# A decoder layer on one core: conditioning slabs moved between stages, their sums in full, and the first LayerNorm shared by two engines

## The chip, the cores and the metric

The kernel runs on one core of one Trainium2 chip. A core has five engines with instruction queues of their own: PE (TensorE: matmuls, with PEld for its weight loads), DVE (VectorE), ACT (ScalarE), POOL (GpSimd) and SP (SyncE, which here only issues DMAs). They wait for each other on semaphores. The metric is the device time of one execution in microseconds (us); the median of the runs counts.

## What is computed

One inference step of a one-layer hybrid decoder, all in float32, for 256 prompt tokens of one sequence and 4 tokens of each of 8 running sequences (288 token columns). Cut to what matters:

```
m = SiLU(c) @ w_ada + b_ada -> shift1, scale1, gate1, shift2, scale2, gate2   # 9 rows (1 prompt, 8 samples), 2048 x 12288
h = x * (1 + scale1) + shift1
P = h @ w_in                                    # 2048 x 4352: RWKV columns, then MLA columns
o_r, S = rwkv7(P[:, :3520], state)              # 16 heads of 64: decays, per-token recurrence, group norm, gate
ctx = attend(q_lat, q_rope, latents, keys)      # 8 MLA heads; samples attend to a paged cache of 2048 positions
mixed = concat(o_r, rmsnorm(ctx @ w_uv)) @ w_out
x  = LN1(alpha * x + gate1 * mixed)
h2 = x * (1 + scale2) + shift2
x  = LN2(alpha * x + gate2 * (relu(h2 @ w_up)^2 @ w_down))      # d_ff = 8192
```

## The kernel before

Everything is kept transposed: a tile is 128 features (partitions) by 288 tokens, and the model width of 2048 is KT = 16 tiles. Weights stream from memory as slabs of 2 MB through a ring of four (`ring`, slab n goes to `ring[n % 4]`); SP issues their loads in order and waits before each that PE has released the slab that was in its place. For the large projections each weight slab is split by ACT (upper part) and DVE (lower part), and PE runs three products (upper x upper, upper x lower, lower x upper: lines 1318 to 1320 and 1336 to 1338) for every 128 x 128 block.

The stages, by the trace: the first conditioning slabs and the parameters (0 to 80 us); the projection w_in in two passes of 35 tiles each (`win_tile(0, t)` to 209.4, `win_tile(1, t)` to 327.3; pass 1 leaves partial sums, pass 2 adds the second half of the features); a gap with the LoRAs, the last tiles' work and conditioning slabs (to 372); four rounds over the RWKV heads, called pairs (`i` = 0 to 3), from 372.0, 436.0, 499.5 and 560.3 to 620.3, each of NCH = 4 chunks `c` of tokens; group norm and MLA query work (to 697); attention over the prompt and over the paged cache (to 835); w_out (to 954); the first LayerNorm (954 to 969), whose products overlap the first up-projection tiles (969 to 994); the feed-forward in four quarters (to 1793); the second LayerNorm.

**The conditioning product.** w_ada is 48 slabs of 2 MB. The nine rows of SiLU(c) are the stationary operand `cT` (32 columns, so PE works on strips of 128 rows x 32 columns, and the array holds four such strips). The first N_ADA = 16 slabs are *early*: `early_product(q)`, 16 matmuls of 256 columns (32 rows in the trace: each float32 matmul leaves two records). Slabs q = 8 to 15 lie in pass 1 of the projection, one after every fourth tile. Four make a *unit* u, whose sums ACT copies (`early_copy`), PE turns (`early_turn`, two transposes) and DVE adds to the bias and puts into `mod` (`early_add`). The other N_LATE = 32 slabs are *late*: 8 of them in the gap, and 6 in each pair. A late slab has four pieces (`late_piece`, 4 matmuls of 256 columns, 8 records), and two slabs make a *group*: ACT copies the bank (`late_copy`, 128 x 512), PE adds up the four strips and turns them in one step with a selection matrix (`group_turn` through `late_turn`, 4 matmuls, 8 records, line 1299), and DVE adds the bias (`late_add`, line 2154). In a pair the pieces are placed by hand: `fill(a, b)` issues pieces a to b - 1 of the pair's 24 at a place in the chunk loop where PE would else wait for another engine. SP loads the late slabs at line 553.

**The end of the pairs.** SP writes out the states of a pair with `states_out(i)` (8 DMAs at line 578 and one at 581). For the last pair it stands ahead of the load of `mla_w_uk` (line 606), for which PE waits in line 1700.

**Attention over the cache.** For m = 0 to 15 PE turns four pages of rope keys (`key_turn`, line 1787) and of latents (line 1801), and `key_scores` multiplies them with the queries: for each of two banks four rope-key products (64 rows x 32 columns, line 1815), then eight latent products (128 x 32, line 1819). POOL issues the loads of the keys (line 485).

**The first LayerNorm.** After the mean and 1/std of the columns (DVE, ends with the RECIPROCAL of line 2550), POOL subtracts the mean from each of 16 tiles (`centre`, line 815), DVE multiplies by 1/std (`scale_tile`, 2555) and, for every second tile, applies scale2 and shift2 to the sample columns (2565, 2566), ACT applies them to the prompt columns and makes the upper part (`high_part`), and DVE the lower part (`low_part`, 2059), for which PE's first up products wait (lines 1950 to 1952, three tiles of output at once). POOL then prepares alpha times the normed tile for the second residual (line 819), tile by tile as the lower parts come. After that POOL's queue holds the squares of the feed-forward (line 826: relu(h)^2 of each output tile), DVE splits these (lines 2016, 2017) and the weight slabs of the tiles from the fourth on (`split_weights`, lines 2484, 2485).

## Time and profile before

| | us |
|---|---|
| median of 3 runs | 1816.94 (1811.23, 1816.94, 1827.2) |
| the profiled execution | 1820.93 |
| its span in the profile | 1819.2 |
| PE busy in it | 1715.5 (94%) |
| DVE, ACT, POOL busy | 1064.8 (59%), 401.7 (22%), 347.3 (19%) |
| memory traffic | 333.70 MB, mean 183 GB/s |
| granted clock of PE, mean | 0.974 of 2.4 GHz |

The profile comes from one execution, whose span lies 1.7 us inside its own time. Every duration below is from it. PE is busy for 94% of the span, so time goes in two ways: work that PE does, and the places where it waits. PE's clock has two levels in the rows, 1.00 (2.4 GHz) and 0.50 (1.2 GHz); stretches at 0.50 follow places where PE had waited.

### The profile page before, as it was taken

How to read it: one execution, taken by the hardware profiler on the slowest of the kernel's cores; microseconds unless marked ns; L12 is line 12 of the kernel's file. 1: busy time of each engine (PE TensorE's matmuls, PEld its weight loads, DVE VectorE, ACT ScalarE, POOL GpSimd, SP SyncE). 2: the span in 40 equal slices, each digit the busy share in tenths (PEclk: the TensorE clock that was granted, in tenths of full speed). 3: DMA queues.
4: the chain of work that ended last, by engine and by line, in shares of the span. 5: the costliest groups of instructions: out<-in, count | busy, mean ns of one | idle time of the engine just before them, and what ended most of it. 6: DMA issues, size and time to landing. Idle time of an engine off the chain costs nothing.

```text
span 1819.2 us, 39372 instructions
## 1 busy us (share of the span) xinstructions
PE 1715.5 (94%) x16252; PEld 1525.8 (84%) x16252; DVE 1064.8 (59%) x1678; ACT 401.7 (22%) x801; POOL 347.3 (19%) x491
## 2 busy tenths in 40 slices
PE   4799999989999799998996999999999999999998
PEld 2599998766677466767996999999999999999997
DVE  0432566545455364447658776677666766666775
ACT  0233545433223224444433000000000000000001
POOL 0000011133333124524216210011000110011511
PEclk9899999999899899999997999999999999999999
DMA  9777843866765825554552645565555555455531
GB/s 360 273 276 279 289 157 130 291 225 215 267 192 190 273 75 150 173 167 148 182 150 66 198 144 185 147 177 158 168 161 164 164 161 175 150 163 162 180 99 53
DMA packets 259243, 333.70 MB, mean 183 GB/s; under 512 B 29922, under 2 KB 198402, under 8 KB 258378
## 3 DMA queue, kind: packets, MB, share of 16 engines
q1 hardware_dynamic: 255026, 324.28, 54.6%
q0 software_dynamic: 3072, 3.15, 0.6%
q10 hardware_dynamic: 978, 3.82, 0.6%
q8 instruction: 132, 2.16, 0.5%
q14 instruction: 35, 0.29, 0.1%
HBM read 323.65 MB, written 7.57 MB: 182 GB/s over the span
## 4 chain that ended last, share of the span: by engine, by line
PE 80%; issue 6%; DMA 5%; DVE 4%; ACT 2%; POOLq 2%; POOL 1%; SPq 0%; DVEq 0%; ACTq 0%
PE bank L1318 16%; PE bank L1320 16%; PE bank L1319 16%; DMA slab<-in_w_ada_dram 4%; PE bank L1336 3%; PE bank L1337 3%; PE bank L1338 3%; PE bank L1392 3%; PE bank L1286 2%; POOLq L482 1%; PE bank L1587 1%; PE bank L1715 1%; PE bank L1574 1%; PE bank L1719 1%; ACT arena_hi L902 1%
## 5 line engine op out<-in xcount | busy, mean ns | idle before, releaser
L1318 PE MATMUL bank<-arena_hi 128*128 128x288 f32 x2224 | 658.4, 296 | 3.5 <-issue 3.5
L1320 PE MATMUL bank<-arena_hi,slab_lo 128*128 128x288 f32 x2224 | 654.3, 294 | 0.0
L1318 PEld LDWEIGHTS bank<-arena_hi 128*128 128x128 f32 x2224 | 417.0, 188 | 4.1 <-issue 4.1
L1320 PEld LDWEIGHTS bank<-arena_hi,slab_lo 128*128 128x128 f32 x2224 | 419.0, 188 | 0.0
L1319 PE MATMUL bank<-hT_lo,arena_hi 128*128 128x288 f32 x1200 | 354.2, 295 | 0.0
L2485 DVE TENSOR_TENSOR slab_lo<-slab,arena_hi 128x2048 fp32r<-128x2048 f32 x127 | 312.8, 2463 | 4.4
L1319 PE MATMUL bank<-arena_hi 128*128 128x288 f32 x1024 | 302.1, 295 | 0.0
L2484 DVE CAST arena_hi<-slab 128x2048 fp32r<-128x2048 f32 x127 | 156.3, 1231 | 237.3 <-PE bank L1320 237.3
L1319 PEld LDWEIGHTS bank<-hT_lo,arena_hi 128*128 128x128 f32 x1200 | 225.5, 188 | 0.0
L1319 PEld LDWEIGHTS bank<-arena_hi 128*128 128x128 f32 x1024 | 192.3, 188 | 0.0
L826 POOL TENSOR_TENSOR arena<-arena 128x288 f32<-128x288 f32 x64 | 67.4, 1053 | 638.6 <-ACT arena L1221 637.8
L1336 PE MATMUL bank<-arena_hi 128*128 128x288 f32 (+2 forms) x560 | 167.6, 299 | 9.9 <-DVE slab_lo L2067 9.9
L1221 ACT ACTIVATE arena<-bank 128x288 f32<-128x288 f32 x64 | 26.4, 412 | 681.7 <-PE bank L1320 676.3
L1337 PE MATMUL bank<-hT_lo,arena_hi 128*128 128x288 f32 (+2 forms) x560 | 165.8, 296 | 0.0
L1338 PE MATMUL bank<-arena_hi,slab_lo 128*128 128x288 f32 (+2 forms) x560 | 165.1, 295 | 0.0
L2067 DVE TENSOR_TENSOR slab_lo<-slab,arena_hi 128x1024 fp32r<-128x1024 f32 (+2 forms) x70 | 83.4, 1195 | 112.0 <-ACT arena_hi L902 111.6
L1336 PEld LDWEIGHTS bank<-arena_hi 128*128 128x128 f32 (+2 forms) x560 | 104.6, 187 | 14.4 <-issue 13.9
L1337 PEld LDWEIGHTS bank<-hT_lo,arena_hi 128*128 128x128 f32 (+2 forms) x560 | 104.7, 187 | 0.1
L1338 PEld LDWEIGHTS bank<-arena_hi,slab_lo 128*128 128x128 f32 (+2 forms) x560 | 104.7, 187 | 0.0
L1392 PE MATMUL bank<-slab,arena 128*32 128x256 f32 x1024 | 75.1, 405 | 7.5 <-DMA slab<-in_w_ada_dram 6.8
L902 ACT ACTIVATE arena_hi<-slab 128x1024 fp32r<-128x1024 f32 (+2 forms) x70 | 71.3, 1024 | 24.2 <-DMA slab<-in_w_in_dram 23.9
L683 POOL COPY arena<-arena 128x1 f32 (+2 forms) x28 | 5.9, 209 | 290.4 <-DVE arena L2099 290.4
(405 smaller groups left out, 2268.0 us busy)
## 6 DMA issues: line engine op xcount, KB each, us to landing
slab<-in_w_ada_dram SPq DMA_DIRECT2D x48, 2048.0 KB, 9.4
slab<-in_w_up_dram SPq DMA_DIRECT2D x32, 2048.0 KB, 10.5
slab<-in_w_down_dram SPq DMA_DIRECT2D x32, 2048.0 KB, 8.3
slab<-in_w_in_dram SPq DMA_DIRECT2D x14, 2048.0 KB, 9.1
slab<-in_cache_latent_dram SPq DMA_DIRECT2D x128, 128.0 KB, 2.4
slab<-in_w_out_dram SPq DMA_DIRECT2D x8, 2048.0 KB, 8.7
slab<-in_w_in_dram SPq DMA_DIRECT2D x2, 1792.0 KB, 8.3
xT<-in_cache_krope_dram POOLq DMA_DIRECT2D x96, 32.0 KB, 2.5
```

The source lines that it names most:

```text
L826: pool.tensor_tensor(relu_sq[:, m % 2, :], relu[:, m % 2, :], relu[:, m % 2, :], ALU.mult).then_inc(up_f, 1)
L902: act.activation(win_hi[:, j % 4, :, 0:w], half_slab[n % RING][:, :, c0:c0 + w], ACT.Copy).then_inc(win_cast, 1)
L1318: pe.matmul(b[0:w, 0:NTOK], w_hi[:, k, 0:w], x_hi[:, k, :], start=(k == 0), stop=False)
L1319: pe.matmul(b[0:w, 0:NTOK], w_hi[:, k, 0:w], x_lo[:, k, :], start=False, stop=False)
L1320: mm = pe.matmul(b[0:w, 0:NTOK], w_lo[:, k, 0:w], x_hi[:, k, :], start=False, stop=(k == KT - 1))
L1336: pe.matmul(b, win_hi[:, j % 4, k, 0:w], h_hi[:, x, :], start=(k == 0), stop=False)
L1337: pe.matmul(b, win_hi[:, j % 4, k, 0:w], hT_lo[:, x, :], start=False, stop=False)
L1338: mm = pe.matmul(b, lo[:, k, c0:c0 + w], h_hi[:, x, :], start=False, stop=(k == 7))
L1392: mm = pe.matmul(b[g:g + 32, c], cT[:, 9 * kk:9 * kk + 32], half_slab[s][:, k, c], start=(kk < 4 and x % 2 == 0), stop=(kk >= KT - 4 and x ...
L2067: dve.tensor_tensor(half_lo[s][:, :, c0:c0 + w], half_slab[s][:, :, c0:c0 + w], win_hi[:, j % 4, :, 0:w].bitcast(F32), ALU.subtract).then_ ...
L2484: ch.link(dve.tensor_copy(hi, slab[s][:, :, c]))
L2485: dve.tensor_tensor(slab_lo[s][:, :, c], slab[s][:, :, c], hi.bitcast(F32), ALU.subtract).then_inc(w_split, 1)
```

## The change

Six edits, independent of each other:

1. **Eight slabs move.** N_ADA goes from 16 to 24 and N_LATE from 32 to 24. The eight slabs of gate1 become early ones, in units 4 and 5. SP loads them between the slabs of pass 2, PE takes one after every fourth tile of pass 2 (and two after tile 27). Each pair now has 4 late slabs (16 pieces) in place of 6.
2. **Late sums in full.** A late piece takes two k for all four groups of 128 columns: 8 matmuls of 128 columns instead of 4 of 256, each strip holding a whole sum. `late_copy` is 128 x 128, `late_turn` is one transpose, and the fills of a pair are all of one piece.
3. **The load of w_uk** is issued ahead of the last `states_out`.
4. **ACT** takes a square root of one element at the end of the last pair.
5. **`key_scores`** runs the rope keys for both banks first, then the latents.
6. **The first LayerNorm**: POOL centres, scales and modulates only the sample columns, four tiles at a time in four linked steps; DVE centres and scales the prompt columns and makes the lower parts. POOL's alpha step for all 16 tiles waits until all 16 lower parts are made.

The core of the diff:

```diff
-N_ADA, N_EARLY = 16, 4
-N_LATE = 32
-GAP_GROUPS, PAIR_GROUPS = 4, 3
+N_ADA, N_EARLY = 24, 6
+N_LATE = 24
+GAP_GROUPS, PAIR_GROUPS = 4, 2
...
-    return q if q < 8 else min(9 + 2 * (q - 8), 22)
+    return q if q < 8 else min(9 + 2 * (q - 8), 22) if q < 16 else min(26 + 2 * (q - 16), 39)
...
-    return 25 + i if half else 8 + 2 * i if i < 7 else 16 + i
+    return (25 + 2 * i if i < 7 else 33 + i) if half else 8 + 2 * i if i < 7 else 16 + i
...
+                if i < 7:
+                    load_early(16 + i)
+                if i == 6:
+                    load_early(23)
...
-            states_out(PAIRS - 1)
             s = WUK % RING
             wait_free(WUK)
             sp.wait_ge(e_t, 12 * PAIRS)
             sp.dma_start(ring[s][:, 0:2 * MH * NOPE].rearrange("p (k c) -> p k c", k=2),
                          a["mla_w_uk"][0].rearrange("(k p) h n -> p k (h n)", p=P)).then_inc(slab_in[s], 16)
+            states_out(PAIRS - 1)
...
-            def centre(base):
-                pool.wait_ge(ln_rstd, base // KT + 1)
-                for k in range(KT):
-                    pool.tensor_tensor(xT[:, k, :], xT[:, k, :], lnb[:, 2, :], ALU.subtract).then_inc(ln_cen, 1)
-            centre(0)
+            pool.wait_ge(ln_rstd, 1)
+            for k in range(0, KT, 4):
+                tiles = slice(k, k + 4)
+                xs = xT[:, tiles, NP_TOK:NTOK]
+                row = lambda r: lnb[:, r:r + 1, NP_TOK:NTOK].to_broadcast([P, 4, 32])
+                by_seq = lambda v: v[:, tiles, NP_TOK:NTOK].rearrange("p k (s t) -> p k s t", t=TS)
+                coef = lambda section: mod[:, section + k:section + k + 4, 1:9].rearrange("p k (s o) -> p k s o", o=1).to_broadcast([P, 4, NS, TS])
+                ch.link(pool.tensor_tensor(xs, xs, row(2), ALU.subtract))
+                ch.link(pool.tensor_tensor(xs, xs, row(3), ALU.mult))
+                ch.link(pool.tensor_tensor(by_seq(hT), by_seq(xT), coef(64), ALU.mult))
+                pool.tensor_tensor(by_seq(hT), by_seq(hT), coef(48), ALU.add).then_inc(h_sample, 4)
+            pool.wait_ge(h_split, 2 * KT)
             for k in range(KT):
-                pool.wait_ge(h_split, KT + k + 1)
                 pool.tensor_scalar(xT[:, k, :], xT[:, k, :], par[:, P + 64 + k:P + 65 + k], par[:, P + 80 + k:P + 81 + k],
...
+                if i + 1 == PAIRS:
+                    act.activation(gnv[0:1, 0, 0:1], eps[0:1, 0:1], ACT.Sqrt)
...
-                if k >= 2:
-                    high_part(1, k - 2, x_hi)
-            for k in (KT - 2, KT - 1):
-                high_part(1, k, x_hi)
+                if k != 1:
+                    high_part(1, max(k - 1, 0), x_hi)
...
+                if t == 16:
+                    early_turn(4)
+                if t % 4 == 3:
+                    early_product(16 + t // 4)
+            early_product(23)
...
+                pe.wait_ge(mod_ready, 5 + n)
...
-                s, c, ks = LATE_SLOTS[L % 2], slice(256 * (x % 2), 256 * (x % 2) + 256), range(4 * (x // 2), 4 * (x // 2) + 4)
+                s = LATE_SLOTS[L % 2]
                 if x == 0:
                     pe.wait_ge(slab_in[s], late_ready(L))
                     if L % 2 == 0:
                         pe.wait_ge(mod_ready, N_EARLY + L // 2)
-                for k in ks:
-                    g, kk = 32 * (k % 4), (L % 2) * (KT // 2) + k
-                    mm = pe.matmul(b[g:g + 32, c], cT[:, 9 * kk:9 * kk + 32], half_slab[s][:, k, c],
-                                   start=(kk < 4 and x % 2 == 0), stop=(kk >= KT - 4 and x % 2 == 1))
+                for k in (2 * x, 2 * x + 1):
+                    kk = (L % 2) * (KT // 2) + k
+                    for g in range(4):
+                        mm = pe.matmul(b[32 * g:32 * g + 32, 0:P], cT[:, 9 * kk:9 * kk + 32], half_slab[s][:, k, g * P:(g + 1) * P],
+                                       start=(kk == 0), stop=(kk == KT - 1))
                 if x == 3:
...
-                group_turn(b, 0, g % 2)
+                pe.transpose(b[:, 0:P], part[:, g % 2, 0:P], ident).then_inc(ada_sum, 1)
...
-                        fill(*((12, 14), (16, 18), (22, 24))[c - 1])
+                        fill(*((10, 11), (12, 13), (15, 16))[c - 1])
...
-                        fill(*((8, 10), (14, 16), (18, 20))[c])
+                        fill(*((8, 9), (11, 12), (13, 14))[c])
...
-                    if c in (1, 3):
-                        turn(1 + c // 2)
+                    if c == 3:
+                        turn(1)
...
-                        fill(10, 12)
+                        fill(9, 10)
...
-                        fill(20, 22)
+                        fill(14, 15)
...
+                if m >= 3 and m % 2:
+                    pe.wait_ge(sa_ctx_n, (m - 1) // 2)
+                for q in range(4):
+                    for e in range(2):
+                        pe.matmul(bank[5 + e][32 * q:32 * q + 32, 0:P], qrs[64 * e:64 * e + 64, seq[q]],
+                                  krS[64 * e:64 * e + 64, m % 2, q * P:(q + 1) * P], start=True, stop=False)
                 for e in range(2):
-                    b = bank[5 + e]
-                    if e and m >= 3 and m % 2:
-                        pe.wait_ge(sa_ctx_n, (m - 1) // 2)
-                    for q in range(4):
-                        pe.matmul(b[32 * q:32 * q + 32, 0:P], qrs[64 * e:64 * e + 64, seq[q]],
-                                  krS[64 * e:64 * e + 64, m % 2, q * P:(q + 1) * P], start=True, stop=False)
                     for r in range(2):
                         for q in range(4):
-                            mm = pe.matmul(b[32 * q:32 * q + 32, 0:P], qs[:, r, seq[q]], latS[:, m % 2, q, r * 256 + e * P:r * 256 + e * P + P],
+                            mm = pe.matmul(bank[5 + e][32 * q:32 * q + 32, 0:P], qs[:, r, seq[q]], latS[:, m % 2, q, r * 256 + e * P:r * 256 + e * P + P],
...
+            def centre(k):
+                dve.tensor_tensor(xT[:, k, 0:NP_TOK], xT[:, k, 0:NP_TOK], lnb[:, 2, 0:NP_TOK], ALU.subtract).then_inc(ln_cen, 1)
+
+            def scale_tile(k):
+                dve.wait_ge(ln_cen, k + 1)
+                dve.tensor_tensor(xT[:, k, 0:NP_TOK], xT[:, k, 0:NP_TOK], lnb[:, 3, 0:NP_TOK], ALU.mult).then_inc(ln_nrm, 1)
             norm(0)
             dve.wait_ge(tile_mm, KT)
-            for k in range(KT + 4):
+            centre(0)
+            for k in range(KT + 2):
+                if k + 1 < KT:
+                    centre(k + 1)
                 if k < KT:
-                    scale_tile(0, k)
-                if k < KT and k % 2:
-                    modulate(k - 1)
-                if k >= 4:
-                    low_part(1, k - 4, x_hi, h_split)
+                    scale_tile(k)
+                if k >= 2:
+                    low_part(1, k - 2, x_hi, h_split)
                 if k == 10:
                     weight_rest(KT + 3)
 
```

How the edits stand in the engines' programs, at the places that matter.

PE in the second chunk of the first pair, before (line 1392 is `late_piece`, 1299 the group turn, the others are the recurrence's products):

```order
L1392 MATMUL bank<-slab,arena 32x256 [waits slab_in0]
L1392 MATMUL bank<-slab,arena 32x256 x7
L1641 MATMUL bank<-arena,slab 64x64 [waits got_d]
L1641 MATMUL bank<-arena,slab 64x64 x3
L1601 MATMUL bank<-arena,slab 64x64 x4
L1392 MATMUL bank<-slab,arena 32x256 x8
L1650 MATMUL bank<-arena 64x64 [waits got_u]
L1650 MATMUL bank<-arena 64x64 x3
L1299 MATMUL bank<-const,arena 128x9 [waits ada_part]
L1299 MATMUL bank<-const,arena 128x9 x3
```

The same place now (1418 is `late_piece`, 1667 the product that was 1641, 1627 the one that was 1601, 1676 the one that was 1650):

```order
L1418 MATMUL bank<-slab,arena 32x128 x8
L1667 MATMUL bank<-arena,slab 64x64 [waits got_d]
L1667 MATMUL bank<-arena,slab 64x64 x3
L1627 MATMUL bank<-arena,slab 64x64 x4
L1418 MATMUL bank<-slab,arena 32x128 x8
L1676 MATMUL bank<-arena 64x64 [waits got_u]
L1676 MATMUL bank<-arena 64x64 x3
L1682 MATMUL bank<-slab,arena 64x64 x2
L1684 MATMUL bank<-xT,arena 64x64 x2
```

Two fills of 8 matmuls of 256 columns have become two of 8 matmuls of 128 columns, and the turn behind line 1650 is gone from this chunk.

SP's loads of pass 2, before (525 is `load_win`, 553 the late slabs), from the second slab of the pass on:

```order
L525 DMA slab<-in_w_in_dram 128x8x512 [waits ada_mm]
L525 DMA slab<-in_w_in_dram 128x8x512 [waits win_mm] x2
L539 DMA x_park<-xT 128x4608 [waits h_sample,h_prompt]
L525 DMA slab<-in_w_in_dram 128x8x512 [waits win_mm] x4
L525 DMA slab<-in_w_in_dram 128x8x320 [waits win_mm]
L553 DMA slab<-in_w_ada_dram 128x8x512 [waits win_mm] x2
L553 DMA slab<-in_w_ada_dram 128x8x512 [waits ada_mm] x2
```

And now (529 is `load_early`, 535 is `load_win`, 567 the late slabs):

```order
L535 DMA slab<-in_w_in_dram 128x8x512 [waits win_mm]
L529 DMA slab<-in_w_ada_dram 128x4x1024 [waits win_mm]
L535 DMA slab<-in_w_in_dram 128x8x512 [waits win_mm]
L529 DMA slab<-in_w_ada_dram 128x4x1024 [waits ada_mm]
L535 DMA slab<-in_w_in_dram 128x8x512 [waits win_mm]
L529 DMA slab<-in_w_ada_dram 128x4x1024 [waits ada_mm]
L553 DMA x_park<-xT 128x4608 [waits h_sample,h_prompt]
L535 DMA slab<-in_w_in_dram 128x8x512 [waits win_mm]
L529 DMA slab<-in_w_ada_dram 128x4x1024 [waits ada_mm]
L535 DMA slab<-in_w_in_dram 128x8x512 [waits win_mm]
L529 DMA slab<-in_w_ada_dram 128x4x1024 [waits ada_mm]
L535 DMA slab<-in_w_in_dram 128x8x512 [waits win_mm]
```

An early slab now stands behind each of the first seven slabs of w_in, so each of those takes the ring's next place.

POOL behind the first LayerNorm's sums, before (815 `centre`, 819 alpha, 826 the squares):

```order
L808 TENSOR_TENSOR arena<-arena,xT 128x288 [waits x_acc1,x_added] x15
L815 TENSOR_TENSOR xT<-xT,arena 128x288 [waits ln_rstd]
L815 TENSOR_TENSOR xT<-xT,arena 128x288 x15
L819 TENSOR_SCALAR xT<-xT,par 128x288 [waits h_split] x16
L826 TENSOR_TENSOR arena<-arena 128x288 [waits up_relu] x2
L826 TENSOR_TENSOR arena<-arena 128x288 [waits f_split,up_relu] x14
```

And now (833 to 836 the samples' four steps, here two of their four rounds, 839 alpha, 846 the squares):

```order
L822 TENSOR_TENSOR arena<-arena,xT 128x288 [waits x_acc1,x_added] x15
L833 TENSOR_TENSOR xT<-xT,arena 128x4x32 [waits ln_rstd]
L834 TENSOR_TENSOR xT<-xT,arena 128x4x32 [waits pool_step]
L835 TENSOR_TENSOR hT<-xT,mod 128x4x32 [waits pool_step]
L836 TENSOR_TENSOR hT<-hT,mod 128x4x32 [waits pool_step]
L833 TENSOR_TENSOR xT<-xT,arena 128x4x32
L834 TENSOR_TENSOR xT<-xT,arena 128x4x32 [waits pool_step]
L835 TENSOR_TENSOR hT<-xT,mod 128x4x32 [waits pool_step]
L836 TENSOR_TENSOR hT<-hT,mod 128x4x32 [waits pool_step]
L839 TENSOR_SCALAR xT<-xT,par 128x288 [waits h_split]
L839 TENSOR_SCALAR xT<-xT,par 128x288 x15
L846 TENSOR_TENSOR arena<-arena 128x288 [waits up_relu] x2
```

Before, the sixteen alpha steps each waited for one lower part (`h_split`); now the first waits for all of them, and the first squares stand behind the sixteenth.

## Rows read from the trace of the kernel before

**Rows 1.** The page: the chain that ended last, share by engine

```profile
PE 80%; issue 6%; DMA 5%; DVE 4%; ACT 2%; POOLq 2%; POOL 1%; SPq 0%; DVEq 0%; ACTq 0%
```

**Rows 2.** What PE waited for: engine, line, releaser, us in total, times, longest

```profile
PE bank L1950 <- DVE hT_lo L2059: 16.6, 3, 13.9
...
PE bank L1392 <- DMA slab<-in_w_ada_dram: 6.8, 6, 1.8
PE bank L1700 <- DMA slab<-in_mla_w_uk_dram: 5.9, 1, 5.9
...
PE bank L1355 <- ACT xT L948: 3.2, 1, 3.2
...
PE bank L1692 <- ACT arena L1077: 1.2, 1, 1.2
PE bank L1787 <- DMA xT<-in_cache_krope_dram: 1.1, 1, 1.1
```

**Rows 3.** Five stretches: length, then each engine's busy us (instructions), clock, DMA share, GB/s

```profile
124.25:139.01 14.76, 14.76 (x133) 13.67 (x136) 4.91 (x4) 5.43 (x8) 0.00 (x0) 1.00 0.77 285
253.37:303.28 49.91, 49.91 (x384) 49.67 (x383) 34.76 (x92) 22.93 (x32) 5.47 (x31) 1.00 0.44 150
266.55:279.72 13.17, 13.17 (x104) 13.17 (x103) 9.15 (x25) 5.97 (x9) 1.45 (x9) 1.00 0.31 107
306.37:309.78 3.41, 3.31 (x17) 2.40 (x18) 2.38 (x3) 3.41 (x7) 0.00 (x0) 0.50 0.00 0
435.99:499.51 63.52, 60.15 (x1138) 41.73 (x1141) 30.88 (x81) 18.30 (x48) 23.42 (x34) 0.92 0.65 219
```

**Rows 4.** Timeline of PE in the second pair: start, us, then line, operation, shapes, count

```profile
446.28 0.64 PE L1392 MATMUL bank<-slab,arena 128*32 128x256 f32 x8
...
492.65 1.07 PE L1392 MATMUL bank<-slab,arena 128*32 128x256 f32 x16
...
496.60 1.06 PE L1299 MATMUL bank<-const,arena 128*128 128x9 f32 x8
```

**Rows 5.** Timeline of PE in the cache part of attention

```profile
785.64 0.38 PE L1858 MATMUL bank<-const,arena 128*128 128x128 f32 x2
...
798.56 0.65 PE L1819 MATMUL bank<-arena 128*32 128x128 f32 x16
799.13 0.42 PE L1815 MATMUL bank<-arena,xT 64*32 64x128 f32 x8
```

**Rows 6.** Timeline of SP at the end of the last pair

```profile
620.78 5.25 SPq L578 DMA_DIRECT2D out_new_wkv_sample_dram<-slab  x8
...
626.79 0.55 SPq L606 DMA_DIRECT2D slab<-in_mla_w_uk_dram  x1
```

**Rows 7.** POOL's last issue of keys, from its timeline

```profile
797.25 0.54 POOL L485 DMA_DIRECT2D xT<-in_cache_krope_dram  x1 [0.17 <-issue]
```

**Rows 8.** Timeline of DVE in the first LayerNorm and behind it

```profile
960.23 1.90 DVE L2555 TENSOR_TENSOR xT<-xT,arena 128x288 f32<-128x288 f32 x2 [1.00 <-POOL xT L815]
...
973.69 0.45 DVE L2555 TENSOR_TENSOR xT<-xT,arena 128x288 f32<-128x288 f32 x1
...
994.49 0.76 DVE L2016 CAST arena_hi<-arena 128x288 fp32r<-128x288 f32 x1 [5.02 <-POOL arena L826]
...
998.04 2.29 DVE L2485 TENSOR_TENSOR slab_lo<-slab,arena_hi 128x2048 fp32r<-128x2048 f32 x1
```

**Rows 9.** Timeline of POOL in the same place

```profile
959.30 13.78 POOL L815 TENSOR_TENSOR xT<-xT,arena 128x288 f32<-128x288 f32 x16 [5.49 <-DVE arena L2550]
...
987.87 3.77 POOL L819 TENSOR_SCALAR xT<-xT,par 128x288 f32<-128x288 f32 x5 [0.54 <-DVE hT_lo L2059]
993.79 1.30 POOL L826 TENSOR_TENSOR arena<-arena 128x288 f32<-128x288 f32 x2 [2.16 <-ACT arena L1221]
```

**Rows 10.** Line 819 alone: durations in ns, least, median, most

```profile
L819 POOL TENSOR_SCALAR xT<-xT,par x16: 579/776/3132, 973.1 to 991.0; 128x288 f32<-128x288 f32 x16
```

**Rows 11.** PE at the first matmul of the fourth up tile, timeline

```profile
1000.48 0.37 PE L1318 MATMUL bank<-arena_hi 128*128 128x288 f32 x1
```

58 lines of the change are left out of this document (27 added, 31 removed).

## The prediction

> **What bounds the kernel now.** I read the page's chain first: PE holds 80% of the chain that ended last [rows 1]. So an edit pays in two ways only, by work taken from PE or by a wait of PE made shorter. Next the waits of PE: 13.9 us for the first lower part of the LayerNorm (16.6 in three waits), 6.8 us in six waits for late conditioning slabs, 5.9 for w_uk, 3.2 behind pass 2, 1.1 for keys [rows 2]. Then the windows, for what a product costs in each pass [rows 3], and the timelines of each edit's place. All sums are made against the profiled execution, 1820.9 us, which lies 0.22% over the median of 1816.9.
>
> **Slabs into pass 2.** In pass 1 four tiles and one product take 14.76 us with PE busy throughout. Sixteen tiles of pass 2 take 49.91 us, 12.5 per four. So a product costs 2.2 us between tiles. Seven at 2.2, the eighth, directly behind the seventh, at 1.8 (32 records, twice a fill of 16 at 1.07 [rows 4], less what they overlap), and two turns of two transposes at 0.2 (half of the row that ends at 0.38 [rows 5] and holds one) make 17.6 us. Against that: in pass 2 the loop between ACT and DVE takes 13.17 us for four tiles, slower than PE's 12.5 [rows 3]; PE runs ahead of it, and the lag comes out as the 3.2 us wait in line 1355 [rows 2], with 3.4 us at half clock behind it [rows 3], which costs 1.7. With 14.7 us of PE work per four tiles the loop no longer lags, and both go: -4.9. Transfers: four tiles now need two slabs, 4.2 MB, in 14.7 us, the 285 GB/s that pass 1 moves without a wait of PE [rows 3]; x_park (128 x 4608 numbers, 2.4 MB) comes on top once; at that rate it is 8.3 us of transfer, most of which the ring's four slabs take up, and I give it 0.7. The sum is +13.4; were a product between tiles worth 1.9, as the eighth one nearly is, it would be +11.3. I take **+12.6** (10.5 to 16; the upper end keeps the 3.2 us wait).
>
> **The pairs.** A fill of 8 matmuls of 256 columns (x16) takes 1.07 us, one of 4 (x8) 0.64 [rows 4]. The form of the new piece, 8 matmuls of 128 columns in 32-column strips, stands in attention: line 1819 takes 0.65, and the next starts 0.57 behind its start [rows 5]. So a new piece costs what an old one cost. A pair has 8 single and 8 double fills now, and 16 single ones afterwards: 8 x 0.43 = 3.4 us less. A turn by selection matrix takes 1.06 [rows 4], a transpose 0.38 [rows 5], 0.7 less. Three turns become two: 1.0 for the one that goes and 0.65 for each of the others, 2.3 in all. That is 5.7 us per pair, 23 for four. New waits, since removed fills had covered part of the chain through ACT and DVE: 0.3 per pair, an estimate without a row of its own, whose upper end is rival 1. Five of the six waits for slabs lie in pairs, 5.0 us; with four slabs in the time of six they go. Sum **-27** (-20 to -34). One slab wait, the longest with 1.8 us [rows 2], lies in the gap; its eight slabs stay, and I leave that wait as it is. The four turns there are 0.7 shorter each, of which the other engines' work hides a part: **-1.6** (-3 to 0).
>
> Here a rule speaks against the change. The Trainium skill, "TensorE: Matmul & The Clock Gate", section "Back-to-back issue gap", has a stream of weight loads and matmuls of 128 columns at about 81 ns per matmul. Its 8 x 81 ns would be 0.65 us a piece in place of 0.57, 7.7 us more for 96 late pieces, which is the milder form of rival 3.
>
> **w_uk.** SP's eight issues of the last states take 5.25 us, and the load of w_uk is issued at 626.79, 6.0 us after 620.78 [rows 6]. Ahead of them it is issued at about 621.1, and PE's wait of 5.9 [rows 2] shrinks to 0.2: **-5.7** (-5 to -6). Behind it stand the states' writes, for which only w_uv waits, needed much later. The square root in ACT sits where ACT has nothing due: 0. PE's one wait on ACT at that place is 1.2 us [rows 2]; if the table's load lay ahead of it, it would grow by about as much again, if the load was in that wait before, shrink by it. I keep 0 between them.
>
> **Keys first.** Each m loses a few switches between 64-row and 128-row strips, some 0.3 us for 16 m, 5 us if nothing followed. But POOL issues the keys without a pause until 797.25 [rows 7], the last ones land after 803, and PE waits for them already [rows 2]. Only what follows the last landing is shorter: 0.7, against which stands a longer wait, after which the clock may fall (0.8). **0** (-5 to +2).
>
> **LayerNorm.** Before: POOL's 16 centrings run from 959.30 to 973.08 [rows 9]; DVE's scalings take 0.95 each beside them and 0.45 alone [rows 8], and PE waits 13.9 us for the first lower part [rows 2], until 969. Now DVE centres and scales 256 columns itself (0.40 each, 256/288 of 0.45), lower part 0.45: 1.25 us a tile, more beside POOL's 16 small steps. First lower part at about 965; PE starts 2.4 to 4 us earlier. Its 144 first products (18.9 us at full clock, plus a half-clock start) end at about 988.5, the last lower part comes at 986.5, one more tile ends PE's ready work at 995.
>
> Then it stalls. The sixteen alpha steps start only now. Each takes at least 0.58 us [rows 10], 9.3 us in all: POOL is free at 995.8. Before, only five of them were left at 987.87, and POOL waited for the first square's input until 993.79 [rows 9]. In DVE's queue the splits of squares 0 and 1 stand ahead of the split of the fourth tile's weights: from 994.49, when square 0 was there, to 1000.33 [rows 8], just when PE came to that tile [rows 11]: 5.8 us. From a first square at 996.4 that gives 1002.3. So tile 4 starts 1.9 us later than before, although PE was ready at 995. Behind a wait of 7 us I expect half clock for one stretch of 3.4 us, as behind the 3.2 us wait [rows 3], which costs 1.7, and 1.0 for splits beside POOL's squares. I take **+4.6** (+2 to +9).
>
> A second rule bears here. The Trainium skill, "SBUF — State Buffer", section "Who interferes with whom", makes the port pair of DVE and GpSimd an exclusive lock, held for a whole instruction: 0.95 against 0.45 in rows 8 agrees, a DVE step waiting out one of POOL's. By it the alpha steps cost DVE nothing while DVE is idle, and would cost 0.5 us per operation in the splits if they lay beside them, 2 us more.
>
> **Sum.** 12.6 - 27 - 1.6 - 5.7 + 0 + 4.6 = -17.1. 1820.9 becomes 1803.8, and scaled to the median 1800 us, 0.94% below.
>
> **Rivals.**
> 1. *The pairs are bound by the chain through ACT and DVE.* Against: PE's longest waits there are 1.8 us, and only for slabs. For: DVE works on the same dependencies, and fills exist to cover them. If half of the 23 us comes back as waits on ACT and DVE, the sum is -5.6: 1811 us.
> 2. *The LayerNorm does not stall:* POOL's steps are done before square 0 is needed, because the last lower part is early. For that it would have to come at 981. Tile 4 would then start at 995: -5 instead of +4.6, in all -26.7: 1790. The opposite, alpha steps at the median of 0.78 and their neighbours contended, 16 x 1.0 instead of 9.3, gives +11, in all -10.4: 1806.5.
> 3. *Short matmuls cost more than half of long ones.* Line 1819 speaks against it, yet its operand is small and lies elsewhere. If a piece takes its full 0.65 [rows 5] with no overlap, +7.7: 1807.5. *This one ends on the other side:* if a matmul of 128 columns cost what one of 256 does (1.00 for 8), the 96 pieces would cost 41 us more, and the result would be 1841. It decides from 0.57 + 17.1/96 = 0.75 us a piece.
> 4. *Pass 2 runs out of slabs.* Twice the slabs pass the ring of four, and x_park lies between them. With a wait of 1.8 us (the longest of that kind) at each of eight slabs the sum is -2.7: 1814. Against it: pass 1 has the same load and no such wait.
> 5. *Keys first pays in full:* -5 more: 1795. POOL's issues speak against it.
>
> **How the numbers follow.** The forecast as it stands 0.42 (alone 1793 to 1807); rival 1 0.20; rival 2 without stall 0.12, with the longer one 0.08; rival 3 at 0.65 0.05, at 1.00 or near it 0.04; rival 4 0.06; rival 5 0.03. The range 1788 to 1814 leaves out the slower form of rival 3, the worst of rival 4 and the best of rival 2, some 2 in 10 with the tails. What a measurement of this kernel can tell from no change is about 1%, 1798.8 to 1835.1. Of the forecast's own 0.42 some 0.22 lies below 1798.8, since its parts are as likely to be too small; with rival 2 without stall, rival 5 and a little of the others this makes 0.42 for faster. Slower by over 1% is rival 3 at its end, and several of the upper ends together: 0.06. The rest, 0.52, is within 1%.
>
> **What would show it.** Pass 2: four tiles and a product in 14.7 us and no wait for the squares of the keys (line 1355 before); wrong if PE waits for slabs there. Pairs: 56 to 58 us for the second in place of 63.5 [rows 3]; pieces that step by 0.57; no waits for slabs; wrong if waits on ACT and DVE grow past 3 us a pair. w_uk: issued before 1 us has passed since the pair's last product, no wait over 1 us. Attention: the wait for keys grows by what key_scores saves. LayerNorm: PE's first product some 3 us earlier after the RECIPROCAL; the alpha steps in one piece of 9 to 10 us behind the last lower part; a wait of PE of about 7 us at the fourth up tile, on DVE's weight split. If that wait is missing, the forecast is too high by 9 us; if the pieces step by over 0.7, it is too low.

## The result, and the profile after

In twenty executions of each kernel on one chip the changed kernel took 1812.13 us in the median (1797.8 to 1846.4) and the kernel before 1819.12 us (1811.2 to 1827.2): a ratio of 0.9959 with a 95% interval of 0.994 to 0.9978, 0.4% faster where 0.94% was forecast. On another chip it was 0.9994 (0.9963 to 1.0026, run f4_changed_again below), so of a gain there nothing is seen. The ratios and their intervals here and below leave out executions more than 1.5% above the fastest of the same kernel (2 of the 20 here, 4 of 12 in run e4), while the medians hold all of them: by the medians alone the changed kernel is at 0.9962 and e4 at 0.9912. The profiled execution took 1815.25 us, its span is 1813.2.

The page of the changed kernel: busy time, the granted clock in 40 slices of 45 us, and the chain that ended last by engine.

```profile
PE 1708.0 (94%) x16908; PEld 1541.1 (85%) x16908; DVE 1057.3 (58%) x1678; ACT 396.8 (22%) x800; POOL 335.7 (19%) x491
...
PEclk7799999996898999999998999999999999999999
...
PE 85%; DMA 5%; DVE 4%; issue 3%; ACT 2%; POOL 1%; POOLq 0%; SPq 0%; DVEq 0%; ACTq 0%
```

Two things differ from the page of before. PE is less busy by 7.5 us, and it has 656 records more. And the clock has the digits 6 and 8 in the tenth and eleventh slice, 408 to 499 us, where the first two pairs lie. What PE waited for (us in total, times, longest), the answer to [rows 2]:

```profile
PE bank L1976 <- DVE hT_lo L2085: 9.2, 2, 8.7
PE bank L1337 <- DVE slab_lo L2515: 6.6, 1, 6.6
PE bank L1318 <- ACT arena L896: 5.7, 3, 3.3
PE bank L1667 <- ACT arena L1067: 4.3, 4, 2.4
PE bank L1600 <- issue: 3.5, 3, 2.6
...
PE bank L1418 <- issue: 3.3, 2, 2.8
PE bank L1613 <- issue: 2.2, 2, 1.1
...
PE bank L1418 <- DMA slab<-in_w_ada_dram: 1.8, 2, 1.2
...
PE bank L1726 <- DMA slab<-in_mla_w_uk_dram: 0.8, 1, 0.8
...
PE bank L1813 <- DMA xT<-in_cache_krope_dram: 0.5, 1, 0.5
```

The waits for slabs (L1418 <- DMA) went from 6.8 to 1.8 us, w_uk (L1726) from 5.9 to 0.8, the keys (L1813) from 1.1 to 0.5, the first lower part (L1976) from 16.6 to 9.2. New are 6.6 us on the weights' split (L1337), 5.7 us for ACT in `early_turn` (L1318), and waits put down to 'issue', in which no semaphore was outstanding.

Where the time went, stage by stage, from the first matmul of one stage to that of the next, in the one profiled execution of each kernel; the last stage ends with the last matmul. The half clock is the time in the stage at 1.2 GHz.

| stage | before us (half clock) | after us (half clock) | difference | forecast |
|---|---|---|---|---|
| start to pass 1 | 79.7 (5.4) | 76.9 (39.5) | -2.8 | |
| pass 2 | 117.5 (3.4) | 138.0 (3.4) | +20.4 | +12.6 |
| gap | 45.1 (0) | 43.3 (0) | -1.8 | -1.6 |
| four pairs | 249.5 (27) | 242.8 (61) | -6.7 | -27 |
| pairs' end to w_uk's product | 11.0 (8.7) | 4.8 (0) | -6.2 | -5.7 |
| from there to the first keys | 64.5 (11.8) | 60.7 (3.4) | -3.8 | 0 |
| keys | 117.3 (3.4) | 111.2 (3.4) | -6.1 | 0 |
| LayerNorm's wait | 15.3 (14.2) | 10.0 (8.6) | -5.3 | together |
| feed-forward to the end | 844.4 (8.1) | 850.1 (13.9) | +5.7 | +4.6 |
| the rest (pass 1, w_out) | | | +0.5 | 0 |

The sum is -6.1. The first row is no part of the change: in the traces of this study the start takes 74.9 to 80.1 us, whatever the kernel. Its half clocks can't be compared either: the clock rows of the trace before begin only at 64.0 us, those of the changed kernel at 16.9, and the mean clock of 0.974 before is too high for the same reason. Two stages missed the forecast upwards, by 7.8 and 20.3 us, and three fell below it, by 6.1, 4.2 and 3.8.

**The pairs.** Their windows, before and then after (length, each engine's busy us with instructions, clock, DMA share, GB/s):

```profile
372.00:435.90 63.90, 58.30 (x1135) 41.29 (x1134) 32.06 (x82) 18.93 (x47) 23.04 (x34) 0.95 0.70 236
435.90:499.40 63.50, 60.13 (x1135) 41.74 (x1134) 30.88 (x81) 18.28 (x48) 23.42 (x34) 0.92 0.65 219
499.40:560.20 60.80, 57.80 (x1139) 40.90 (x1137) 30.80 (x81) 18.57 (x48) 23.48 (x34) 0.96 0.69 230
560.20:621.50 61.30, 57.90 (x1136) 41.18 (x1135) 25.70 (x72) 17.10 (x45) 12.99 (x15) 0.95 0.64 216
```

```profile
387.90:457.10 69.20, 64.07 (x1181) 47.20 (x1180) 31.59 (x81) 17.94 (x46) 23.05 (x34) 0.75 0.54 176
457.10:516.30 59.20, 54.37 (x1179) 42.25 (x1178) 29.37 (x80) 17.20 (x47) 23.53 (x34) 0.91 0.48 152
516.30:575.00 58.70, 53.69 (x1180) 40.92 (x1181) 29.36 (x80) 17.10 (x48) 23.54 (x34) 0.91 0.51 165
575.00:630.70 55.70, 52.39 (x1176) 40.14 (x1177) 25.52 (x71) 17.14 (x46) 12.98 (x15) 0.94 0.50 165
423.10:460.70 37.60, 37.09 (x393) 25.12 (x393) 12.48 (x35) 6.47 (x19) 11.16 (x21) 0.50 0.45 157
```

The first pair became 5.3 us longer, the others 4.3, 2.1 and 5.6 shorter. The last row is one stretch of 37.6 us at half clock, most of it in the first pair; before, the longest in the pairs was 10.2 us. PE is busy for 37.09 us of it, so not every stretch at 0.50 goes with waits. And in the timeline of PE stand two idle stretches of 2.6 and 2.9 us that end for no semaphore:

```profile
484.74 1.13 PE L1600 MATMUL bank<-slab 64*64 64x64 f32 x25
488.46 0.69 PE L1600 MATMUL bank<-slab 64*64 64x64 f32 x7 [2.59 <-issue]
...
544.20 0.43 PE L1418 MATMUL bank<-slab,arena 128*32 128x128 f32 x8 [2.85 <-issue]
```

The queue that fetches instructions shows what was late. Three windows of the DMA view up to the first of these ends, 480.6 to 485.9, 485.9 to 487.1 and 487.1 to 488.5: share of the 16 DMA engines in 40 slices, then the queues with packets, MB and share.

```profile
DMA  0000000009865989879797999999999999999999
...
q1 hardware_dynamic: 679, 1.37, 76.3%
```

```profile
DMA  9999895999898959998989599989897999898999
...
q1 hardware_dynamic: 227, 0.46, 100.3%
q8 instruction: 1, 0.02, 5.6%
```

```profile
DMA  7999999997997767926140400101001010101001
...
q1 hardware_dynamic: 137, 0.25, 48.5%
```

For 5.3 us no instruction block came, and for the last 4 of them a slab took nearly all of the DMA engines; then one of 16 KB landed, at 487.1, and PE went on 1.4 us later. That pattern repeats: in all the traces here together there are 34 idle stretches of 1 us or more of this kind in the pairs, and each ends 1.2 to 1.6 us after such a block has landed.

What a new piece costs stands in PE's timeline (here one in the second pair, and what follows it):

```profile
473.34 0.65 PE L1418 MATMUL bank<-slab,arena 128*32 128x128 f32 x16
473.92 1.15 PE L1600 MATMUL bank<-slab 64*64 64x64 f32 x26
```

PE's next product starts 0.57 us behind the piece's start, as forecast.

**Pass 2.** PE's two long waits there, from its timeline:

```profile
270.79 0.44 PE L1318 MATMUL bank<-const,arena 128*128 128x128 f32 x2 [1.89 <-ACT arena L896]
...
320.55 0.58 PE L1318 MATMUL bank<-const,arena 128*128 128x128 f32 x2 [3.31 <-ACT arena L896]
```

Both are transposes of `early_turn`, waiting for ACT's copy of the sums, 5.2 us together. A window of four tiles and a product takes 14.7 us, as forecast. The second wait also brings the 3.4 us at half clock that stood behind line 1355 before.

**The LayerNorm.** POOL and DVE behind the lower parts, from their timelines:

```profile
976.62 9.09 POOL L839 TENSOR_SCALAR xT<-xT,par 128x288 f32<-128x288 f32 x16 [14.45 <-DVE hT_lo L2085]
985.67 1.29 POOL L846 TENSOR_TENSOR arena<-arena 128x288 f32<-128x288 f32 x2
...
957.14 0.63 DVE L2584 TENSOR_TENSOR xT<-xT,arena 128x256 f32<-128x256 f32 x1
...
986.37 0.75 DVE L2042 CAST arena_hi<-arena 128x288 fp32r<-128x288 f32 x1 [9.87 <-POOL arena L846]
...
989.91 2.64 DVE L2515 TENSOR_TENSOR slab_lo<-slab,arena_hi 128x2048 fp32r<-128x2048 f32 x1
```

The alpha steps run in one piece of 9.09 us behind the last lower part, the square waits for them, and the weights of the fourth tile are split at 992.5, after PE had waited 6.6 us. All of this is as forecast. But DVE was faster than forecast: its steps beside POOL took 0.63 (row 957.14) where I had let them nearly double, and once POOL was done a tile took 1.04 to 1.09 us instead of 1.25. So PE's first up product came 5.3 us earlier than before (forecast: 2.4 to 4), the last lower part was 29.2 us behind the LayerNorm's first matmul where the forecast had 32.6, and the fourth tile came 1.3 us earlier than before instead of 1.9 later.

### The profile page after: what moved, and what is told of

It is laid out like the page before. It is cut to its first block, busy times and chain, and to the rows that moved or that the text cites. A ratio compares the mean times of both kernels' runs of the same rounds, so it can differ in the third digit from the quotient of the medians.

```text
span 1813.2 us, 40684 instructions
## 1 busy us (share of the span) xinstructions
PE 1708.0 (94%) x16908; PEld 1541.1 (85%) x16908; DVE 1057.3 (58%) x1678; ACT 396.8 (22%) x800; POOL 335.7 (19%) x491
## 4 chain that ended last, share of the span: by engine, by line
PE 85%; DMA 5%; DVE 4%; issue 3%; ACT 2%; POOL 1%; POOLq 0%; SPq 0%; DVEq 0%; ACTq 0%
PE bank L1337 16%; PE bank L1339 16%; PE bank L1338 16%; PE bank L1355 4%; PE bank L1356 4%; PE bank L1357 4%; PE bank L1418 3%; DMA slab<-in_w_ada_dram 3%; PE bank L1308 2%; PE bank L1827 1%; DMA slab<-in_w_in_dram 1%; PE bank L1613 1%; PE bank L1600 1%; PE bank L1745 1%; PE bank L1741 1%
## 5 line engine op out<-in xcount | busy, mean ns | idle before, releaser
L1337 PE MATMUL bank<-arena_hi 128*128 128x288 f32 x2224 | 659.3, 296 | 10.1 <-DVE slab_lo L2515 6.6
L1337 PEld LDWEIGHTS bank<-arena_hi 128*128 128x128 f32 x2224 | 417.7, 188 | 10.7 <-issue 10.7
L1418 PE MATMUL bank<-slab,arena 128*32 128x128 f32 x1536 | 64.8, 302 | 5.1 <-issue 3.3
L1308 PE MATMUL bank<-slab,arena 128*32 128x256 f32 x768 | 52.4, 425 | 14.4 <-DMA slab<-in_w_ada_dram 14.0
## 6 DMA issues: line engine op xcount, KB each, us to landing
slab<-in_w_ada_dram SPq DMA_DIRECT2D x48, 2048.0 KB, 10.2
```

What stands on the lines that cost most here:

```text
L1308: mm = pe.matmul(b[32 * g:32 * g + 32, 0:256], cT[:, 9 * kk:9 * kk + 32], quad_slab[n % RING][:, k, 256 * g:256 * g + 256], start=(kk == 0 ...
L1337: pe.matmul(b[0:w, 0:NTOK], w_hi[:, k, 0:w], x_hi[:, k, :], start=(k == 0), stop=False)
L1418: mm = pe.matmul(b[32 * g:32 * g + 32, 0:P], cT[:, 9 * kk:9 * kk + 32], half_slab[s][:, k, g * P:(g + 1) * P], start=(kk == 0), stop=(kk = ...
```

## How the time depends on the clock

Each execution has its span and its mean granted clock c, and 2(1 - c) of the span is its time at half clock. Over 35 executions of the kernel before that time lies between 108 and 168 us, and the execution's time follows it with 0.38 us for each us (correlation 0.95). For the changed kernel it is 97 to 221 us in 20 executions and 0.36 per us (0.98). In the 17 sets of executions here the correlation is 0.90 to 0.99 in all but two (0.54 in e1, 0.43 in the kernel before beside g1 to g3), with 0.29 to 0.42 us for each us, but for e2. So two medians can be compared as they stand, and brought to the same half clock; the table gives both (130 us of half clock, 0.37 us per us). Each ratio is against the kernel before on the same chip; the column at 130 us also lets kernels of different chips stand side by side, as the kernel before is there within 0.8 us on its four chips.

| kernel | executions | median | half clock, median (range) | at 130 us | ratio to before (95%) |
|---|---|---|---|---|---|
| before (four chips) | 88 | 1817.9 to 1821.2 | 134 to 138 (101 to 168) | 1816.9 to 1817.7 | 1 |
| changed | 20 | 1812.1 | 132 (97 to 221) | 1811.1 | 0.9959 (0.994 to 0.9978) |
| f4 changed again | 12 | 1822.9 | 158 (104 to 194) | 1809.8 | 0.9994 (0.9963 to 1.0026) |
| e1 sums alone | 12 | 1818.9 | 125 (105 to 138) | 1820.7 | 0.9991 (0.9962 to 1.002) |
| e2 old sums | 12 | 1823.5 | 169 (115 to 682) | 1809.8 | 0.9992 (0.9957 to 1.0027) |
| e3 late turns | 12 | 1813.6 | 145 (104 to 233) | 1805.1 | 0.9933 (0.99 to 0.9966) |
| e4 alpha behind | 12 | 1804.6 | 131 (89 to 228) | 1804.5 | 0.9881 (0.9846 to 0.9915) |
| f1 three mends | 6 | 1803.1 | 139 (104 to 170) | 1799.8 | 0.99 (0.9858 to 0.9942) |
| f2 dense | 12 | 1816.7 | 118 (101 to 146) | 1821.7 | 0.999 (0.9962 to 1.0017) |
| f3 keys alone | 12 | 1822.8 | 146 (112 to 172) | 1816.3 | 1.001 (0.9983 to 1.0037) |
| g1 slabs stay | 6 | 1801.3 | 117 (100 to 148) | 1805.4 | 0.9885 (0.9844 to 0.9925) |
| g2 new sums | 6 | 1802.3 | 126 (82 to 181) | 1800.7 | 0.9851 (0.9804 to 0.9898) |
| g3 as f1 | 6 | 1801.2 | 142 (115 to 174) | 1799.8 | 0.9892 (0.9844 to 0.994) |
| h1 small loads | 10 | 1801.8 | 128 (79 to 163) | 1801.9 | 0.99 (0.9868 to 0.9932) |

At equal clock the change is worth 6 to 8 us on both chips (for the first one, whose set of the kernel before has no clocks on record, against the sets of the other chips). What differs between its two sets is the half clock, 132 and 158 us.

The column of half clocks holds a second finding. In the kernels with 24 pieces of work in each pair (before, e1, f2, f3, g1) no one of 130 executions had more than 172 us at half clock; of the 86 executions of the kernels with 16 pieces and full loads, 19 had more, up to 233 and once 682.

## The experiments

**e1: the new form of the sums alone, in the kernel before.**

```diff
-                for k in ks:
-                    g, kk = 32 * (k % 4), (L % 2) * (KT // 2) + k
-                    mm = pe.matmul(b[g:g + 32, c], cT[...], half_slab[s][:, k, c], ...)
+                for k in (2 * x, 2 * x + 1):
+                    for g in range(4):
+                        mm = pe.matmul(b[32 * g:32 * g + 32, 0:P], cT[...], half_slab[s][:, k, g * P:(g + 1) * P], ...)
```

> The kernel before with edit 2 alone: all 32 late slabs stay where they were, in the new form (8 matmuls of 128 columns a piece, one transpose a turn). Theory A (PE's clock: the pairs of the changed kernel run longer at half clock because the dense conditioning products were taken out of them): the products stay in the pairs here, so half clock in the pairs stays near the 34 us of before, idle put down to 'issue' stays near 2 us, and the cheaper turns (16 turns, 0.5 to 0.7 us each) make it 6 to 10 us faster than before. Theory B (the doubled number of matmul instructions outruns their delivery to PE): idle put down to 'issue' in the pairs grows from 2 us to 9 us or more, as in the changed kernel, and the kernel is no faster than before.

The waits of PE put down to 'issue' in the pairs are now these, in place of the 2.0 us of the kernel before:

```profile
PE bank L1393 <- issue: 3.2, 2, 2.9
PE bank L1588 <- issue: 2.6, 2, 1.4
PE bank L1575 <- issue: 2.1, 1, 2.1
...
PE bank L1484 <- issue: 0.8, 3, 0.3
...
PE bank L1548 <- issue: 0.5, 1, 0.5
```

Together 9.2 us. The pairs took 252.2 us against 249.5, in spite of the cheaper turns, with as little half clock (23.8 us) as before; PE's waits for slabs there also grew, from 5.0 to 8.2 us, so the stalls are not the whole of the loss. At equal clock the kernel is 3 us slower than before, in the medians 1.6 us faster, which is within the noise: no gain of 6 to 10 us is seen. Theory B gives the stalls, theory A the clock; both stand, for different parts.

**e2: the changed kernel with the old form.** The edit of e1 the other way round, with `late_copy`, `late_turn` and `late_add` as before.

> The changed kernel with the late form of before (4 matmuls of 256 columns a piece, partial sums, turn by selection matrix), all else as changed. Theory A: the pairs run at half clock as long as in the changed kernel (50 us or more between 388 and 631), and the 12 dearer turns make it 5 to 8 us slower than the changed kernel. Theory B: idle put down to 'issue' falls from 9 us to about 2, the pairs become some 7 us shorter for it, and the total is within 3 us of the changed kernel.

'Issue' in the pairs fell to 3.2 us and the pairs from 242.8 to 237.6 us, though the turns are dearer. At 130 us of half clock the kernel is level with the changed one (1809.8 and, in its two sets, 1811.1 and 1809.8), so what the cheap turns give, the stalls take. Half clock in the pairs stayed at 58 us, as theory A says. The four pairs in one window, the kernel before and then e2:

```profile
372.00:621.50 249.50, 234.14 (x4538) 165.10 (x4537) 119.44 (x316) 72.88 (x185) 82.93 (x117) 0.95 0.67 225
391.50:629.10 237.60, 227.15 (x4250) 160.46 (x4249) 114.57 (x312) 72.00 (x183) 83.24 (x117) 0.88 0.51 164
```

PE waited for 9.9 us there and for 14.8 in the kernel before, so more waiting is not what brought the lower clock. One of its executions took 1918 us, with 682 us at half clock (it lies off the line of 0.37, at about 0.19 per us).

**e3: turns and key sums later.**

```diff
-                if t == 16:
+                if t == 18:
                     early_turn(4)
...
-                if mt == 28:
+                if mt == 30:
                     early_turn(5)
-                if mt in (29, 31):
-                    kk_sums((mt - 29) // 2)
+                if mt in (30, 32):
+                    kk_sums((mt - 30) // 2)
```

> The changed kernel with PE's turn of unit 4 two tiles later, that of unit 5 two tiles later, and the sums of the keys one tile later, so that ACT's copies are there. If the two waits of PE for ACT (1.9 and 3.3 us, and the half clock behind the second) are what pass 2 cost beyond the forecast, pass 2 (first tile to last) becomes 5 to 7 us shorter than the 138.0 us of the changed kernel and the total as much. Rival: the lag of ACT behind PE only moves the wait to the sums of the keys (3.2 us there before), and less than 2 us is gained.

Pass 2 took 131.1 us instead of 138.0, with PE busy all through and at full clock:

```profile
204.70:335.80 131.10, 130.86 (x1123) 120.79 (x1122) 77.96 (x192) 55.73 (x81) 11.54 (x58) 1.00 0.78 283
```

That is +13.6 against the kernel before, where the forecast's own sum, before I took 12.6, was 13.4. The rival, that the wait only moves, fell. The total was to fall as much: the median (1813.6) does not show it, at equal half clock it is 6.0 us less than the changed kernel's.

**e4: alpha steps behind the squares.**

```diff
-            for k in range(KT):
-                pool.tensor_scalar(xT[:, k, :], ...).then_inc(xa2_ready, 1)
...
             for m in range(KT):
                 square(0, m)
+                if m >= 2:
+                    alpha_step(m - 2)
+            alpha_step(KT - 2)
+            alpha_step(KT - 1)
```

> The changed kernel with POOL's sixteen alpha steps one by one behind the squares 2 to 15 of the first quarter, instead of all ahead of square 0. If the 6.6 us wait of PE on the weights' split and the half clock behind it come from the alpha steps ahead of the squares, both go, and from the sum of the LayerNorm to the end it is 6 to 8 us shorter than the 860.1 us of the changed kernel. Rival: DVE's splits beside POOL's steps become dearer and the fourth tile waits for something else; less than 3 us is gained.

From the LayerNorm's wait to the end 851.1 us instead of 860.1: 9.0 us, somewhat more than expected, 6.6 of it the wait and the rest put down to the clock (5.3 us at half clock in the feed-forward instead of 13.9). DVE's and POOL's steps did get dearer where they overlap, as the rival and the prediction's second rule have it (a split of 2.29 us took 2.64, an alpha step of 0.58 took 2.75), but PE's only wait on a split was 0.3 us.

**f3: the keys first, alone in the kernel before.** The edit of `key_scores` in the diff above.

> The kernel before with edit 5 alone, the rope keys of both banks first. Theory: the saving comes in full, since the keys of POOL's last issues land before PE wants them: from the first turn of keys to the last 111 to 112 us in place of 117.3, and the kernel is 4 to 6 us faster than before. Rival, the one of the forecast: PE waits for the last keys instead, and less than 1 us is gained.

The stage of the keys took 113.2 us against 117.3, 4.1 less; PE waited 2.2 us for keys where it had waited 1.1, but for earlier ones, not for the last. The whole kernel shows 1.0 us at equal clock and nothing in the medians. So the stage is shorter, but how much of it reaches the end of an execution these runs leave open, between 1 and 4 us. In the changed kernel the last keys were there 2.4 us after POOL's last issue, in the kernel before 5.9 us after it, here 3.4: the forecast took one landing for a floor.

**f2: the removed amount of work put back.** In the kernel of e2 each piece of a pair's second half is issued twice.

```diff
-                    mm = pe.matmul(b[g:g + 32, c], ...)
+                    for n in range(1 + again):
+                        mm = pe.matmul(b[g:g + 32, c], ...)
```

> The changed kernel with late sums in the form of before and each piece of a pair's second half issued twice onto the same sums (so gate and shift values come out too large): PE has 8 pieces more per pair, about 3.4 us each pair and 14 in all, and as many matmuls as the kernel before. Theory A (the clock falls in the pairs because the dense products were taken out): half clock in the pairs falls from the 58 us of the same kernel without the doubling to 20 to 35, and the pairs take no more than 5 us longer in spite of the 14 us of work. Rival: the clock there does not depend on these products; half clock stays at 50 us or more and the pairs take 12 to 14 us longer.

Half clock in the pairs fell from 58.1 to 27.4 us, and over whole executions from 169 to 118 us in the median. The pairs took 238.2 us, 0.6 more than without the 14 us of work. The medians of the executions, on different chips, are 1816.7 and 1823.5 us, and the ratios to the kernel before 0.999 and 0.9992, the same within their intervals; at equal half clock the doubling costs 11.9 us. The windows of the four pairs:

```profile
387.10:449.00 61.90, 57.27 (x1125) 40.50 (x1117) 28.82 (x74) 18.00 (x44) 23.07 (x34) 0.93 0.56 176
449.00:506.10 57.10, 55.79 (x1125) 40.04 (x1125) 29.39 (x80) 17.69 (x46) 23.53 (x34) 0.97 0.52 167
506.10:568.00 61.90, 60.51 (x1130) 42.37 (x1129) 29.84 (x81) 17.69 (x46) 23.50 (x34) 0.89 0.49 157
568.00:625.20 57.20, 56.20 (x1132) 40.73 (x1132) 26.28 (x75) 16.58 (x42) 12.65 (x14) 0.97 0.49 158
```

This is the run that shows the cause: work that computes nothing new costs nothing to be seen where it keeps the clock up. The transfers are as in e2 (157 to 176 GB/s; e2 has 164), so they are not what changed the clock.

**f4: the changed kernel again.**

> The changed kernel once more, unaltered, for a second trace of it beside the others. Theory B says the idle put down to 'issue' in the pairs comes back at the same places with the same 9 to 10 us; theory A says that one of the four pairs again shows a stretch at half clock of 30 us or more, not necessarily the same pair, and takes 10 us longer than its neighbours for it. If neither repeats, both are accidents of one execution.

Both came back: 10.4 us of 'issue' in the pairs, with the two long ones at the same instructions' lines (L1600 and L1418), and one pair with 34.4 us at half clock, this time the last, which took 66.7 us where its neighbours took 57 to 61.

**h1: small loads.**

```diff
-                sp.dma_start(half_slab[s], half_rows(L)[:, :, c:c + G_COLS])
+                n = KT // 2 if L < 2 * GAP_GROUPS else 1
+                sp.dma_start(half_slab[s][:, 0:n, :], half_rows(L)[:, 0:n, c:c + G_COLS])
```

> The changed kernel with an eighth of each late slab of the pairs loaded (256 KB in place of 2 MB; the rest of the slab keeps what was there, so shift2, scale2 and gate2 come out wrong), all instructions as in the changed kernel. If PE's stalls of 2.3 to 2.9 us in the pairs come from a 16 KB block of instructions that lands late beside the transfer of a slab, they go with the transfers: idle put down to 'issue' in the pairs falls from 9 or 10 us to 2 or less, and blocks land less than 5 us apart where PE is fast. If PE simply runs through its instructions faster than blocks can be fetched whatever the load, it stays at 7 us or more. The pairs' half clock should stay as it is (45 us or more), since the matmuls are the same.

The instructions are the same, and of the idle put down to 'issue' in the pairs 1.7 us is left:

```profile
PE bank L1419 <- issue: 0.9, 1, 0.9
...
PE bank L1510 <- issue: 0.6, 2, 0.3
...
PE bank L1601 <- issue: 0.2, 1, 0.2
```

So the longest stalls need both, the form with more instructions and a slab in transfer. The pairs took 226.1 us, 16.7 less than in the changed kernel; two of them had no half clock at all and took 52.5 and 51.7 us. I had expected the half clock to stay above 45 us; it was 41, where the eight other traces with the slabs moved and no work doubled have 58 to 103, so the stalls or the waits for slabs may have a part in it too; one trace leaves that open.

**f1 and g3: three mends together** (old sums, e3, e4).

> The changed kernel with three mends together: late sums in the form of before, turns of units 4 and 5 and the sums of the keys later, alpha steps behind the squares. If the three are independent, as their traces so far say (pass 2 shorter by 6.9 us, feed-forward by 9.0, pairs by 5 from stalls of PE's instruction stream less dearer turns), the median falls by 15 to 21 us below the changed kernel's, near 1794. Rival: the time of the pairs is set by the clock in each execution and the gain of the old form is lost in it; then 12 to 16 us, all from the other two.

> The kernel of run f1_best unaltered, to stand beside the other two on one chip: 1.0% below the kernel before, as in its first runs (0.990), if that was no accident of six executions.

1803.1 and 1801.2 us, ratios of 0.99 and 0.9892. The expected 1794 was missed. Beside the changed kernel on the same chip (f4, 1822.9) f1 is 19.8 us lower, within the 15 to 21, but some 7 of them are f4's longer half clock: at 130 us of half clock the kernel gained 10.0 us over f4 and 11.3 over the first set of the changed kernel (1799.8 against 1809.8 and 1811.1), about what e3 and e4 give together (6.0 and 6.6), and the old form of the sums added nothing. That is the rival's picture, somewhat below its 12 to 16 us.

**g2: the same with the new sums.**

> The kernel of run f1_best with the late sums in full (8 matmuls of 128 columns a piece, one transpose). Theory B: stalls of PE's instruction stream come back, 9 to 11 us in the pairs against about 3, and take what the cheaper turns give (12 turns of 0.7); brought to the same time at half clock the two are within 3 us. If the stalls were harmless, it would be 6 to 8 us faster than f1_best.

1800.7 against 1799.8 us at equal half clock, within its 3 us, though g2's six executions scatter by about 6 us around the line; 9.7 us of 'issue' in the pairs.

**g1: the slabs left in the pairs.**

> The kernel of run f1_best with the eight slabs put back into the pairs: placement and late form of the kernel before, with edits 3 to 6 and the alpha steps behind the squares. If moving the slabs is worth what it seems at equal clock (pairs about 20 us less, pass 2 13 us more with the later turns), this one is 5 to 8 us above f1_best once both are brought to the same time at half clock. Theory A adds that its half clock is 15 to 30 us less per execution, worth 6 to 11 us at 0.37 us each, so that the medians of the two as they stand are within 5 us of each other. Rival: the clock does not follow the placement; then the medians differ by the same 5 to 8 us.

At equal half clock the kernel with the slabs in the pairs is 5.6 us slower (1805.4 against 1799.8), and its half clock is 117 us in place of 142. The medians are 1801.3 and 1801.2, with ratios known to 0.4 or 0.5%. No gain of edit 1, the greatest part of the change, is seen here: what it takes from PE it seems to lose to the clock. The trace of g1 limits the account, though. The slabs are back in its pairs, and yet these took 258.9 us, with 52 us at half clock:

```profile
368.90:627.80 258.90, 243.94 (x4537) 170.57 (x4537) 118.67 (x316) 74.25 (x187) 82.85 (x117) 0.90 0.64 217
```

That is less than the 83 and 103 us of g3 and g2, and nearly twice the 24 to 27 us of before, e1 and f3. The work in the pairs lowers their half clock; it does not hold it at 27 us in every execution. The fastest ratio measured is that of g2, 0.9851, but the intervals of e4, f1, g1, g2 and g3 overlap, and none can be called the best of them.

## Why the prediction was wrong

It forecast 1800 us and faster by 0.94%; 1812.1 and 0.4% were measured. The time lies in the range of 1788 to 1814, but by luck: two stages came out 28 us above the forecast, and 14 us of that were made up where others came out below it. Step by step:

- **Slabs into pass 2, +12.6, measured +20.4.** The price of a product (2.2 us) and the 14.7 us for four tiles and a product held. The term that failed is "two turns of two transposes at 0.2": they waited 5.2 us for ACT's copies, and half clock came back. (The sum has the two turns at 0.4 us together; four transposes at 0.2 would be 0.8, which changes little.) I had priced the instruction and not asked when its input is there, though ACT's lag behind PE stood in the same sentence. e3 shows it: without the waits the term is +13.6.
- **The pairs, -27, measured -6.7.** A piece does cost 0.57 us, the waits for slabs went (6.8 to 1.8), and with small loads and hardly any half clock two pairs took 52 us, less than the 55.6 that the forecast makes on average. The steps that failed are two terms that stood in the sum at nothing: 7.6 us more of stalls of the instruction stream (9.6 against 2.0), and 34 us more at half clock. At 0.37 each the latter is 12.6 us, an estimate from the spread of whole executions; together 20.2, as much as the miss of 20.3. The runs e1, f4 and h1 show the first, e2 and f2 the second, and g1 bears it out in part.
- **The gap, -1.6, measured -1.8.** Held.
- **w_uk, -5.7, measured -6.2,** and behind it 3.8 us more, where 8.4 us less ran at half clock. The wait had cost its clock as well, it seems; in f4 the two stages gained 5.1 and 2.3 us, so the second figure is not a firm one.
- **Keys first, 0, measured -6.1,** and -4.1 when it is the only edit. Rival 5, to which I gave 0.03, was nearer. The step that failed is "the last ones land after 803" as a floor: POOL's last issue stayed about where it was (795.9 after 797.3), but the keys landed 2.4 us behind it instead of 5.9.
- **LayerNorm, +4.6, measured +0.4.** The stall, its place, its length and its cause held (9.09 and 6.6 us; e4 removes it). The last lower part was mis-sized by 3.4 us, partly since DVE's contended steps took 0.63 us instead of about twice 0.40, partly since an uncontended tile took 1.04 to 1.09 us instead of 1.25.
- **Rivals.** Rival 1 gave the right number, 1811, for the wrong cause: PE's waits on ACT at the chunks' products grew by 1.9 us in the four pairs together, its other waits on ACT shrank by about as much, and those on DVE grew by 0.2. Rival 3's milder form is out, as a piece costs 0.57. The Trainium skill, "TensorE: Matmul & The Clock Gate", section "Back-to-back issue gap", has 81 ns a matmul; these took 72 (0.57 us for eight), and 55 where one piece follows another (0.44 us). But short matmuls were dearer after all, through the number of instructions. Rival 4 did not occur.

Neither of the pairs' two missing terms stood in the list of waits of the kernel before with more than 2 us. Both are side effects: the work that was moved had helped to keep the clock up, and the old form of what stayed had needed half as many instructions.
